# Z units regrouped to 512 features, tail keys packed in pairs, parameter chain and two evictions of u moved, in a hybrid S5 and attention layer

## What was changed

The last twelve of the sixteen units of z are done as three groups of 512 features in five banks, as the gate groups are, with their own waits for banks; VectorE scales four tiles of a group together between stretches of the scan, and the sample tile is gated by ScalarE, turned by four transposes and stored apart. The heads' order in z_b and w_out_b is changed on the host to fit the attention. In the attention the normalization is written in two operations, the last 64 of the 192 keys going to a tile of their own in which two heads lie side by side; these tails take two transposes of 128 columns where four of 64 were, and the weighing is two matmuls with Vm and one with Vt, which is block diagonal, where two and two were. ScalarE's first exponential stands ahead of the stores of u, and VectorE evicts u's units 3 and 4 earlier in its program.

```diff
@@ -56,7 +56,9 @@
 SBUF0 = 16512
 C_AT = (8, 11, 13, 16)
 NTOK = 10
-NGRP = 42
+NGRP = 54
+U_ZG = 22
+ZGS = 3
 SQ_LAG = 8
 SSM_BANK = (6, 7, 5, 6)
@@ -153,9 +155,10 @@
     biasS = at("biasS", M + 0, [P, 2, SKEYS])
     Kb = at("Kb", M + 288, [P, BAND])
     Vm = at("Vm", M + 480, [P, HD])
-    Vt = at("Vt", M + 544, [HD, HD])
-    PTm = at("PTm", M + 608, [P, 512])
-    PTt = at("PTt", M + 1120, [HD, 512])
+    Vt = at("Vt", M + 544, [P, P])
+    PTm = at("PTm", M + 672, [P, 512])
+    PTt = at("PTt", M + 1184, [P, 256])
+    tails = at("tails", E, [P, 2, 2, HD])
     Qs = at("Qs", M + 1632, [HD, 16, ST])
     Ks = at("Ks", M + 1888, [HD, 2, SKEYS])
...
     Sb = at("Sb", T + 4096, [P, 4, BAND])
...
+    h_fin = at("h_fin", M + 1792, [P, PAIRS, 2])
+    hs_fin = at("hs_fin", M + 1856, [P, PAIRS, 2, SB])
+    zbuf = at("zbuf", E, [P, 4, WB])
     zbt = [at(f"zbt{i}", E + 1280 + 256 * i, [P, (256, 256, P)[i]]) for i in range(3)]
     PTsm = at("PTsm", E + 2048 - 128, [P, 256])
...
     Hst = at("Hst", S + 1152, [P, 8, NCH])
...
+        zs_buf = (zs_early, zs_early, zs_late)
+        zs_bank = (0, 5, 7)
+
+        def z_bank(zg, i):
+            return (5 * zg + i + 4) % 8
 
@@ -680,9 +691,12 @@
                 last.then_inc(v_ready, 1)
 
             z_unit(U_Z + 3, 1)
-            with pe.Fori(2, 8) as i:
-                for p in range(2):
-                    z_unit(U_Z + 2 * i + p, p)
+
+            def turn_zs(zg):
+                pe.wait_ge(gs_free, zg + 1)
+                for f in range(4):
+                    last = nc.tensor.transpose(ps[:, zs_bank[zg], P * f:P * f + P], zs_buf[zg][:, P * f:P * f + P], ident[:])
+                last.then_inc(mixs_turned, 1)
 
             def y_unit(c):
@@ -708,17 +722,16 @@
             def turn():
                 for j in range(4):
                     nc.tensor.transpose(ps[:, 7, j * P:(j + 1) * P], Sb[:, j, 0:P], ident[:])
-                    last = nc.tensor.transpose(ps[0:64, 5, j * P:(j + 1) * P], Sb[:, j, P:BAND], ident[:])
+                for j in range(2):
+                    last = nc.tensor.transpose(ps[:, 5, j * P:(j + 1) * P],
+                                               tails[:, j].rearrange("p r k -> p (r k)"), ident[:])
                 last.then_inc(turned, 1)
 
             def weigh():
-                for keys, pt in ((Vm, PTm), (Vt, PTt)):
-                    for par in range(2):
-                        last = nc.tensor.matmul(
-                            ps[64 * par:64 * par + 64, 7, 0:256].rearrange("p (j q) -> p j q", j=4), keys[:],
-                            pt[:].rearrange("k (j a q) -> k j a q", j=4, a=2)[:, :, par, :],
-                            start=keys is Vm, stop=keys is Vt)
-                last.then_inc(pv_done, 1)
+                for h in range(2):
+                    nc.tensor.matmul(ps[64 * h:64 * h + 64, 7, 0:256], Vm[:], PTm[:, 256 * h:256 * h + 256],
+                                     start=True, stop=False)
+                nc.tensor.matmul(ps[:, 7, 0:256], Vt[:], PTt[:], start=False, stop=True).then_inc(pv_done, 1)
 
             def sample_scores(c):
...
-                                pt[:, kv * P:(kv + 1) * P].rearrange("k (j a q) -> k j a q", j=4, a=2)[:, :, par, :],
+                                pt[:, kv * P + 64 * par:kv * P + 64 * par + 64].rearrange("k (j q) -> k j q", j=4),
@@ -759,7 +772,7 @@
                 if k == 8:
                     pe.wait_ge(pt_copied, 3 * c + 1)
                     scores(c, 1)
-                    pe.wait_ge(vb_loaded, 64 * c + 32)
+                    pe.wait_ge(vb_loaded, 96 * c + 48)
                     weigh()
                 if k == 12:
...
@@ -786,21 +799,60 @@
                                                 start=opens, stop=final and w is w_lo)
                 return last
 
+            def z_bank_free(zg, i):
+                t = 5 * zg + i - 8
+                if zg == 0:
+                    if i < 4:
+                        pe.wait_ge(v_evac[i // 2], 4)
+                    else:
+                        pe.wait_ge(acc_free, U_Z + 3 - NTOK)
+                elif t >= 0:
+                    if t == 4:
+                        pe.wait_ge(mixs_done, 1)
+                    else:
+                        pe.wait_ge(g_free, t // 5 * 4 + t % 5 + 1)
+
+            for zg in range(ZGS):
+                for k in range(KT):
+                    if k % 4 == 0:
+                        pe.wait_ge(w_split, U_ZG + 4 * zg + k // 4 + 1)
+                    if k == 4 and zg:
+                        turn_zs(zg - 1)
+                    for i in range(TT):
+                        if k == 0:
+                            z_bank_free(zg, i)
+                        last = split_tile(z_bank(zg, i), k // 4 % 2, k, k % 4 * WB, i, x_tiles, k == 0, k == KT - 1)
+                        if k == KT - 1 and i < 4:
+                            last.then_inc(g_tile, 1)
+                    if k % 4 == 3:
+                        last.then_inc(proj_done, 1)
+
             def g_group(c, first):
+                if first:
+                    pe.wait_ge(mixs_done, 2)
+                    pe.wait_ge(g_free, 9)
                 y_unit(c)
                 for k in range(KT):
                     if k % 4 == 0:
                         pe.wait_ge(w_split, U_G + 4 * c + k // 4 + 1)
+                    if first and k == 2:
+                        turn_zs(2)
+                    if first and k == 7:
+                        pe.wait_ge(mixs_done, 3)
                     attend(c, k)
                     for i in range(TT):
                         if k == 0:
...
-                                if i < 4:
-                                    pe.wait_ge(acc_free, U_G - 2 - NTOK + i // 2 + 1)
+                                if i == 0:
+                                    pe.wait_ge(g_free, 11)
+                                elif i == 1:
+                                    pe.wait_ge(g_free, 12)
+                                elif i == 2:
+                                    pe.wait_ge(gs_free, 3)
                             elif i < 4:
-                                pe.wait_ge(g_free, 4 * c + i - 3)
+                                pe.wait_ge(g_free, 4 * c + i + 9)
                             else:
-                                pe.wait_ge(gs_free, c)
+                                pe.wait_ge(gs_free, c + 3)
...
@@ -1011,12 +1065,12 @@
                               kk[:]).then_inc(blk_stored, 16)
 
             hi(4, 0, 2)
+            act.wait_ge(ssm_loaded, SSM * 16)
+            A(sp["dt"][:], sp["dt"][:], ACT.Exp).then_inc(par_act, 1)
             for p in range(2):
                 act.wait_ge(u_first, p + 1)
                 act.dma_start(u_scr[p], u_out[p][:]).then_inc(u_stored[p], 16)
 
-            act.wait_ge(ssm_loaded, SSM * 16)
-            A(sp["dt"][:], sp["dt"][:], ACT.Exp).then_inc(par_act, 1)
             act.wait_ge(par_dve, 1)
             A(sp["mag"][:], sp["arg"][:], ACT.Exp).then_inc(par_act, 1)
@@ -1154,10 +1208,46 @@
 
             act.wait_ge(m_zeroed, 1)
             load_y(act.dma_start, 0)
-            with act.Fori(2, 7) as i:
-                for p in range(2):
-                    gate_z(i, p)
+
+            def hi_z(n):
+                hi(n, n % 2, n // 2)
+
+            def z_samples(zg):
+                act.wait_ge(proj_done, U_ZG + 4 * zg + 4)
+                if zg == 1:
+                    act.wait_ge(z_stored[1], 48)
+                A(zs_buf[zg][:], ps[:, z_bank(zg, 4), :], ACT.Silu, scale=rt[:, TT - 1:TT]).then_inc(gs_free, 1)
+
+            def z_gates(zg):
+                for i in range(4):
+                    act.wait_ge(g_free, 4 * zg + i + 1)
+                    A(zbuf[:, i, :], zbuf[:, i, :], ACT.Silu).then_inc(gated, 1)
+                act.wait_ge(gated, 4 * zg + 8)
+                act.dma_start(z_scr[4 * zg + 4:4 * zg + 8, :, 0:PROMPT].rearrange("t p n -> p t n"),
+                              zbuf[:]).then_inc(z_stored[0], 16)
+
+            def z_turned(zg):
+                act.wait_ge(mixs_turned, zg + 1)
+                A(zs_buf[zg][:], ps[:, zs_bank[zg], :], ACT.Copy).then_inc(mixs_done, 1)
+                act.wait_ge(mixs_done, zg + 1)
+                act.dma_start(z_scr[4 * zg + 4:4 * zg + 8, :, PROMPT:TOK].rearrange("t p n -> p t n"),
+                              zs_buf[zg][:].rearrange("p (t n) -> p t n", t=4)).then_inc(z_stored[1], 16)
+
+            for zg in range(2):
+                n = U_ZG + 4 * zg
+                hi_z(n + 2)
+                if zg:
+                    z_turned(0)
+                hi_z(n + 3)
+                hi_z(n + 4)
+                z_samples(zg)
+                hi_z(n + 5)
+                z_gates(zg)
+            hi_z(U_ZG + 10)
+            z_turned(1)
+            hi_z(U_ZG + 11)
             act.wait_ge(scan_done, 1)
+            act.wait_ge(z_stored[1], 64)
             stage_h(act.dma_start, 0)
             for p in range(2):
                 act.wait_ge(q_stored[p], 64)
```

(125 more changed lines are left out.)

## The program it belongs to

```python
h = _rmsnorm(x, norm_gain) @ w_in                       # 2048 -> 8448
u, z_a, q, k, v, z_b, g_a, g_b = jnp.split(h, SPLITS, axis=-1)   # u, z_a, q, z_b 1024; k, v 128; g_a, g_b 2048
# _s5(u): discretized complex states, 64 groups x 16 channels, scanned over the tokens -> y_ssm
# _band_attention: 16 heads of 64, 2 kv heads, chunks of 64 queries, each over 192 keys; softmax with sinks
g = jax.nn.gelu(y_ssm, approximate=False)
br_a = g * jax.nn.sigmoid(g @ w_glu + b_glu) * jax.nn.silu(z_a)
br_b = o_attn * jax.nn.silu(z_b)
mixed = jax.nn.sigmoid(g_a) * (br_a @ w_out_a) + jax.nn.sigmoid(g_b) * (br_b @ w_out_b)
return x + mixed @ w_o
```

## The kernel as it stood

| | before |
|---|---|
| median time of 3 runs | 1551.42 us (1551.1 to 1551.95) |
| time of the profiled execution | 1548.85 us |
| its span | 1547.1 us |
| PE busy | 1530.3 us (99%), 8861 instructions |
| PEld busy | 1321.7 us (85%) |
| DVE busy | 656.6 us (42%) |
| ACT busy | 423.5 us (27%) |
| POOL busy | 485.1 us (31%) |
| DMA | 209.26 MB, mean 135 GB/s |
| granted TensorE clock | 1.0 |
| chain that ended last | PE 94%, DVE 4%, issue 1%, DMA 1% |

### Its profile

How to read it: one execution, slowest core, us unless ns; L and a number is a source line. 1 busy time by engine, 2 the same in 40 slices (tenths; PEclk the granted TensorE clock), 3 DMA queues, 4 the chain that set the end, 5 groups by cost and what they waited for, 6 DMA issues and landing times.

```text
span 1547.1 us, 22408 instructions
## 1 busy us (share of the span) xinstructions
PE 1530.3 (99%) x8861; PEld 1321.7 (85%) x8861; DVE 656.6 (42%) x1032; ACT 423.5 (27%) x576; POOL 485.1 (31%) x117
## 2 busy tenths in 40 slices
PE   7999999999999999999999999999999999999998
PEld 7989888999999978777787887779988888888887
DVE  7798871238786142433425233347512233500000
ACT  7302232421111313333232332334501112311110
POOL 4233232323233232232322322233333333333331
PEclk9999999999999999999999999999999999999999
DMA  7525449743223454455545455446324324342440
GB/s 276 139 72 166 133 143 178 224 146 116 98 107 110 131 145 107 124 150 140 126 122 140 120 134 147 131 170 226 130 101 150 129 76 150 116 149 75 132 147 35
DMA packets 166635, 209.26 MB, mean 135 GB/s; under 512 B 106640, under 2 KB 124848, under 8 KB 152880
## 3 DMA queue, kind: packets, MB, share of 16 engines
q1 hardware_dynamic: 63840, 133.85, 28.5%
q10 hardware_dynamic: 102736, 74.57, 16.2%
HBM read 162.99 MB, written 42.76 MB: 133 GB/s over the span
## 4 chain that ended last, share of the span: by engine, by line
PE 94%; DVE 4%; issue 1%; DMA 1%; SPq 0%; ACT 0%; ACTq 0%; DVEq 0%
PE ps L782 34%; PE ps L473 21%; PE ps L877 14%; PE ps L570 9%; PE ps L785 8%; PE ps L694 1%; PE ps L717 1%; PE ps L703 1%; DVE pt L1411 1%; PE ps L677 1%; DVE ssum L1392 1%; PE ps L743 1%; DMA x_raw<-in_xT 1%; PE ps L551 1%; PE ps L711 0%
## 5 line engine op out<-in xcount | busy, mean ns | idle before, releaser
L440 POOL TENSOR_TENSOR w_lo<-raw,w_hi 128x2048 fp32r<-128x2048 f32 (+1 forms) x111 | 484.5, 4367 | 1036.8 <-ACT w_hi L910 1036.8
L910 ACT ACTIVATE w_hi<-raw 128x2048 fp32r<-128x2048 f32 (+1 forms) x111 | 197.2, 1777 | 674.4 <-PE ps L785 278.4
L782 PE MATMUL ps<-x_hi,w_hi 128*128 128x512 f32 x512 | 205.6, 402 | 0.0
L782 PE MATMUL ps<-x_hi,w_lo 128*128 128x512 f32 x512 | 199.8, 390 | 0.0
L782 PE MATMUL ps<-x_lo,w_hi 128*128 128x512 f32 x512 | 199.7, 390 | 0.0
L473 PE MATMUL ps<-x_hi,w_hi 128*128 128x320 f32 x768 | 176.7, 312 | 12.1 <-DVE x_lo L1400 8.2
L473 PE MATMUL ps<-x_lo,w_hi 128*128 128x320 f32 x768 | 175.7, 310 | 0.0
L473 PE MATMUL ps<-x_hi,w_lo 128*128 128x320 f32 x768 | 175.6, 310 | 0.0
L473 PEld LDWEIGHTS ps<-x_hi,w_hi 128*128 128x128 f32 x768 | 128.8, 189 | 13.3 <-POOL w_lo L440 8.5
L473 PEld LDWEIGHTS ps<-x_lo,w_hi 128*128 128x128 f32 x768 | 129.0, 189 | 0.0
L473 PEld LDWEIGHTS ps<-x_hi,w_lo 128*128 128x128 f32 x768 | 129.0, 188 | 0.0
(11 more groups left out here) (254 smaller groups left out, 2434.4 us busy)
## 6 DMA issues: line engine op xcount, KB each, us to landing
raw<-in_wts SPq DMA_DIRECT2D x99, 1024.0 KB, 5.0
g_scr<-gbuf ACTq DMA_DIRECT2D x8, 1024.0 KB, 8.1
gate_in<-g_scr ACTq DMA_DIRECT2D x8, 1024.0 KB, 6.2
x_raw<-in_xT SPq DMA_DIRECT2D x16, 320.0 KB, 7.8
z_scr<-E ACTq DMA_DIRECT2D x16, 320.0 KB, 2.2
Y<-in_x_tok ACTq DMA_DIRECT2D x20, 256.0 KB, 4.6
out_y_tok<-Y ACTq DMA_DIRECT2D x20, 256.0 KB, 2.9
c_scr<-powers SPq DMA_DIRECT2D x16, 256.0 KB, 4.2
```

The source lines that it names most:

```text
L440: return nc.gpsimd.tensor_tensor(w_lo[p][:, cols], raw[p][:, cols], w_hi[p][:, cols].bitcast(F32), ALU.subtract)
L782: last = nc.tensor.matmul(ps[:, bank, :], w[p][:, col + P * i:col + P * i + P], act[:, 0:PROMPT], start=opens, stop=final and w is w_lo)
L910: return nc.scalar.activation(out, in_, func, **kw)
```

## Measured

Run time went down by 1.0%.

| | before | after |
|---|---|---|
| median time | 1551.27 us (1551.1 to 1551.95, 4 runs) | 1534.27 us (1533.48 to 1534.6, 4 runs) |
| ratio | | 0.9895, 95% interval 0.9883 to 0.9906 |
| profiled span | 1547.1 us | 1532.4 us |

What follows compares the result with a forecast made beforehand. The prediction took TensorE to set the time: 4.6 us from the z groups, 7 from the attention and 3.5 from the parameter stretch, 15.1 us off 1551.4, giving 1536.5 us, range 1531.5 to 1542.5.

Steps and rivals of the forecast that it cites:

- What bounds it: In the z units and gate groups TensorE runs almost without a gap, so only its own work and few waits count.
- The z units as groups: Twelve z units at 169.1 us become three groups at 163.2 us; with sample turns added, net 4.6 us less.
- The turns of the samples: In the z groups, twelve transposes of the sample tile add about 1.3 us on TensorE, 0.11 us each.
- The attention: In each of sixteen attentions, fewer transposes and a shorter weighing save 0.44 us, 7 us in all.
- The two transposes: In each attention two transposes of eight go, at 0.11 us each, saving 0.22 us.
- The weighing: In each attention, eight instructions taking 1.16 us become six, estimated 0.22 us less.
- The start: In the parameter stretch, TensorE's 3.7 us of waits for two evictions of u shrink by 3.5 us.
- The seams: Counter-case at three z group ends: VectorE's scan or ScalarE's waits stall TensorE 6 us each, giving about 1554 us.
- The scan's slack: VectorE was busy 11.22 of 14 us in a unit, so 24 steps fit between groups and banks free in time.
- The longer normalization: In the attention, the longer normalization on VectorE lies beside the path; no time was counted for it.

## Afterwards

### Why the prediction was right

The forecast was 1536.5 us with a range of 1531.5 to 1542.5 us; the kernel takes 1534.27 us, 17.0 us less than before. Point by point, for a reader who has only the profile and the times:

- **What bounds it.** The reading that TensorE is nearly without a gap, and that only its own work and its few waits count, held. The main cause of the gain is work taken from TensorE, 484 matmul instructions fewer (8377 against 8861). In the profiles about 10.4 us is this work, 4.8 us in the z units and 5.6 us in the gate groups; 4.1 us is the start, most of it a wait for VectorE, and 0.9 us a wait for ScalarE ahead of the output products. Made one at a time, the start alone measured 4.06 us less, the attention alone 6.21 us and the z groups with the output wait 3.94 us, together 14.2 us, against 1549.72 us for the kernel before on the chip of these runs. The whole change was measured beside other runs of it, at 1551.27 us.

- **The z units as groups (forecast 4.6 us less).** Right. Both forms stream the same number of columns; the twelve units have 1152 matmuls of 320 columns, the three groups 720 of 512. At 146.8 ns and 226.7 ns each that is 0.416 ns a column and 13.6 ns for every matmul beside its columns, so that 432 fewer are 5.9 us. The turns of the samples take 0.44 us a group, and the forecast took off all three. The stretch from the last unit in the old form to the first S5 output shrank from 183.23 to 178.44 us, 4.8 us; it holds two of the turns, so the same sum gives 5.0 us for it. The Trainium skill, in "TensorE: Matmul & The Clock Gate", section "Back-to-back issue gap", has an isolated gap of N / 2.4 + 2.5 ns; the slope agrees with the trace, 0.416 ns a column, and the part beside the columns is 13.6 ns here, so the measurement decides. For a stream of matmuls the same section gives about 131 ns each at N = 512, which the 226.7 ns of this trace do not bear out either.

- **The attention (forecast 7 us less).** The direction was right and the term somewhat too large. A group's period fell from 65.99 to 65.22 us, 0.77 us, which is 6.1 us in eight groups. The gate groups together gave 5.57 us, since a turn of z samples, 0.44 us, moved into the first. The two transposes gave what they were put down for, 0.22 us. The weighing was mis-sized: the forecast took 0.22 us off for eight instructions becoming six, as if all cost the same. The four instructions that go, placed in halves of the array, took 145 ns each, and the two with Vt that come in their place take the whole array and 215 ns each, so that 0.58 us became 0.43 us, 0.15 us less. Measured, the weighing and the k step behind it fell together by 0.16 us. Their parts moved otherwise: the weighing grew from 1.16 to 1.21 us, and the step fell from 2.96 to 2.75 us. This was shown by turning the weighing round, with the same instructions: the step behind it went back to 2.95 us, and the weighing to 1.01 us where a whole-array step stood ahead of it. About 0.2 us goes with each change from matmuls that are placed in the two halves of the array to such that take it whole; the new weighing has this change inside it and the old one had it behind it, so that the change costs the same in both. By the Trainium skill, "TensorEngine Tiling (Array Packing)", section "Key Properties", "Changing tiling mode (not just tile) drains the TensorE"; the trace agrees for the change from halves to the whole, with about 0.2 us, and shows nothing for the change from the whole to halves, behind which the instructions with Vm took 0.58 us as they did behind the scores.

- **The start (forecast 3.5 us less).** Right, and somewhat small. TensorE waited 3.7 us for two evictions of u. From its sums for the rmsnorm to the end of the seventh unit of u it now takes 66.25 us for the same 451 instructions and not 70.39 us. The forecast gave two causes, the evictions' new places and VectorE's chain of parameters, whose exponential on ScalarE no longer stands behind the stores of u; the second is nearly the whole. With only the exponential moved both evictions came 3.1 us earlier, 0.3 us of the 3.7 us of waiting was left, and the same stretch took 66.77 us.

- **The seams, the strongest way to the other side (6 us at each of three).** None came. The chain goes from group to group with only the 0.44 us of a turn between, and TensorE waited for no bank of a z group. The scan's slack, read from VectorE being busy 11.22 us of 14, was enough for 24 steps between groups. The longer normalization stayed beside the path too, since the attention alone gave 6.21 us, all of the 6.1 us that TensorE's rows say.

- **What the forecast left out.** The first output product's fifth and sixth banks no longer wait for a unit's last sigmoid. Before, the product's second k step began 4.34 us after the GLU's end, and after, 3.43 us; with the old wait put back ScalarE's sigmoid released TensorE again there. That is 0.9 us, a term that the forecast had at nothing.

- **How near the sum came.** Part of it is luck: errors of its terms cancelled. The attention was put about 0.9 us too high (7 against 6.1 us). The start was put 0.6 us too low, and the 0.9 us of the output products at nothing. The four terms read from the traces make 15.4 us (4.1, 4.8, 5.6 and 0.9) against a forecast of 15.1 us and a measured 17.0 us, so 1.6 us of the gain stands in none of them.

- **The time against the spans.** The medians differ by 17.0 us, the profiled spans by 14.7 us. The profiled execution of the kernel before took 1548.85 us, 2.4 us under its own median, and on the chip of the experiments its 17 runs lay between 1548.78 and 1551.85 us, with a median of 1549.72 us. In the pair of profiles the kernel after also began its sums for the rmsnorm 1.0 us later than the kernel before. So I put the rest down to this spread, which is not shown; what makes it was not looked into.

### What to carry to other kernels

Where TensorE is busy all the time, count its matmuls and not only its columns: the same columns in longer matmuls saved 13.6 ns for each one that went. Cost a small product together with the step behind it, since a change from halves to the whole of the array shows up in either, and price its instructions by their form: 145 ns in halves and 215 ns over the whole array, for the same 256 columns. A short wait of the busy engine for an eviction may have its cause two engines back, here one exponential queued behind stores that it didn't need: find it in the chain before moving the eviction itself.

### What the runs showed of the hardware

- A change from matmuls placed in halves of the array (outputs 0 to 63 and 64 to 127, or rows 0 to 63 and 64 to 127) to such that take it whole took about 0.2 us: 2.75 us for a k step behind the matmul with Vt over 128 outputs, 2.94 to 2.96 us behind scores or a weighing that ended in halves; turned round, the extra moved along, 0.63 against 0.43 us for the same matmul with Vt. The other way there was no extra: 0.58 us for the instructions with Vm behind a whole-array step and behind the scores. Nor was there one inside the old weighing, between its matmuls over 128 rows and over 64: all eight instructions took 1.16 us, 145 ns each. The old transposes with 64 outputs, all in partitions 0 to 63, had a step of 2.75 us behind them, and so no such extra, while the sample's scores, all in rows 0 to 63, had one of 2.94 us behind them. What decides was not tried.
- Two matmuls of 256 columns, each for half of the output partitions, took 0.58 us in four instructions, 145 ns each; one matmul of 256 columns for all 128 took 0.43 us in two, 215 ns each. By that pace the two one behind the other would take 0.86 us, an estimate. The old transposes took 0.11 us each with 64 outputs as with 128, so fewer outputs did not make those shorter. This suggests that the two halves ran side by side in part, and that the 0.2 us above is their running out; neither was tested by itself.
